# Two edits in a two-layer decoder step: probabilities scaled in place before a plain transpose in the prompt attention, and another order of VectorE's operations in the RWKV chunk stage

## The chip, the cores and the metric

The kernel runs on one core of a Trainium2 chip. The metric is the device time of one launch in microseconds (us). The changed kernel computes the same outputs from the same inputs as the kernel before. All data are float32.

## The reference, cut to what matters

One step of a decoder with two layers is computed for 512 new prompt tokens and for 8 sample tokens. Layer 0 is an RWKV-7 mixer with a mixture of experts; layer 1 is sparse attention with a mixture of experts. The two places that matter here are these.

In the RWKV mixer each of 16 heads keeps a 64 x 64 state `S` that every token updates:

```
sa = einsum('bhij,bhj->bhi', S, -kk_t)
S  = S * d_t[:, :, None, :] + sa[..., None] * (kk_t * a_t)[:, :, None, :] + v_t[..., None] * k_t[:, :, None, :]
o  = einsum('bhij,bhj->bhi', S, r_t)
```

In the attention every prompt query has three branches, compressed, selected and window, each a softmax times values; a gate per head and branch weighs them:

```
pr = masked_softmax(sc, mask);  o_branch = einsum('btgrs,bsgd->btgrd', pr, vblk)
o  = sum(gates * branches)
```

## The kernel before, in words

The program is a row of stages. Each stage writes one instruction list per engine, and the lists are tied by semaphores; between stages all engines meet. No planner orders the two stages of this case: the order on each engine is the order of the calls written there.

**The chunk stage (`rwkv_chunks`, 270 to 505 us)** works on 8 chunks of 64 tokens, all 16 heads at once (two heads per tile of 128 partitions, eight tiles). Within a chunk the token recurrence is solved by inverting a triangular 64 x 64 matrix per head in doubling levels: level by level TensorE forms `X` (join product), `T` and `TT`, VectorE adds them into `chunk.T` and `chunk.TT` (L1167), ScalarE copies `X`, `O`, `U` and others out, and GpSimd prepares the masked `join` tiles (L1121). Three chunks are in flight: in step `n` of the loop, chunk `n-1` gets its solution `U`, its outputs `O` and `O2` and its state change `Z`; chunk `n` gets levels 3 to 5; chunk `n+1` gets its score products `G` and `L` and levels 1 and 2. TensorE's products rotate through four banks (4 to 7) in the order of the list `made` (L831); a product can start only when the product four places before it has been taken out. So `Z` (L1029) goes into the bank that `L` had, and `L` is taken by `start`, VectorE's pair L1177 and L1179. `start_turned` is a second VectorE pair (L1171, L1173) that makes the start value of `chunk.TT`; only the level-1 product asks for it. `step_state` (L1186, L1188) adds `Z` into the state. VectorE also carries the state update of the 8 sample tokens, cut into pieces `sample(n, 0)` to `sample(n, 5)` (L1190 to L1221) that are put between the others; four quarters of eight pieces each are done in steps 1 to 6. Piece 5 of a quarter signals `stepped`, on which SyncE stores the new state and GpSimd forms the next outer product (L1140); SyncE then loads the quarter after next.

**The prompt attention stage (`prompt_attention`, 1187 to 1414 us)** has 8 head pairs `m` with 9 units each, 72 units `x`: one compressed unit (31 keys, all 512 queries), then two each (selected, window) for query tile `n` = 3, 0, 2, 1, with 128(n+1) keys. I call a pair's nine units a group. A unit passes through the engines so:

- `scores(x)`, TensorE: query times keys, negated, into two banks (one per head of the pair).
- `minima(x)`, VectorE: causal mask and row minimum (L2499).
- exponentials, ScalarE (L2443), into `prob[x % 4]`, with row sums.
- `weights(x)`, VectorE: gate over row sum, two small operations (L2521, L2523).
- GpSimd makes `diag[x % 4]`: the identity with each row scaled by that weight, one instruction per head (L2476). The compressed unit multiplies its probabilities in place instead (L2469).
- `turn(x)`, TensorE: `prob` times `diag` (L2394), one product per block of 128 keys and head: this transposes and scales at once. The compressed unit uses plain transposes (L2391).
- ScalarE copies head 0's result out of its bank (L2454), VectorE head 1's (L2538).
- `mix(x)`, TensorE: values times the transposed probabilities (L2412), summed over all units of the pair.

The order by step `x` is, on TensorE: `scores(x)`, `mix(x-5)`, `turn(x-3)`; on VectorE: `minima(x)`, `weights(x-1)`, copy of `x-3`; on ScalarE: exponentials of `x`, copy of `x-3`; on GpSimd one unit after another. There is one bank per head for the turned probabilities, so `turn(x)` waits for the copies of `x-1`.

Of the kernel before, what the change touches and what calls it, by code (L numbers as in the profile page):

```python
# [9 lines left out]
ALU = mybir.AluOpType  # L10
# [5 lines left out]
P = 128  # L16
# [755 lines left out]
def rwkv_chunks(c):  # L772

    nc, io = c.nc, c.io
# [54 lines left out]
    for n in range(-1, NCH + 1):  # L829
        A, B, last = (n if 0 <= n < NCH else None), (n + 1 if n + 1 < NCH else None), (n - 1 if n >= 1 else None)  # L830
# [4 lines left out]
    for name, n in made:  # L835
        if n is None:
            continue
        x = 4 if name in ("G", "BK") else turn % 4
# [9 lines left out]
    with c.stage("rwkv_chunks") as st:  # L848
# [294 lines left out]
        @block.vector  # L1143
        def _(dve):
            tt = nc.vector.tensor_tensor
            for x in range(6):
                dve.wait_ge(turned, x + 1)
                if x >= 4:
                    dve.wait_ge(rows_out[x % 4], 16)
                for k in range(2):  # L1150
                    nc.vector.tensor_copy(rows[x % 4][:, 512 * k:512 * k + 512],
                                          c.bank[2 * (x % 2) + k][0:NB, :]).then_inc(rows_moved, 1)
            nc.vector.memset(Z, 0.0).then_inc(state_ready, 1)
            dve.wait_ge(table_in, 16)

            def masks(n):
                produced(dve, "G", n)
                w = chunk[n]
                for q in range(2):
                    other = half[1 - q]  # L1160
                    tt(w.MT[other], both[q][other, :, CH:2 * CH], wide(const("before")[other]), ALU.mult)
                    dve.wait_ge(lt_ready, 2 * n + q + 1)
                    last = tt(w.reads[q], both[q][:, :, 0:CH], wide(const("upto")), ALU.mult)
                last.then_inc(took("G", n), 1)

            def add(name, n, dst):
                tt(dst, dst, produced(dve, name, n), ALU.add).then_inc(took(name, n), 1)  # L1167

            def start_turned(n):
                w = chunk[n]  # L1170
                tt(w.TT, w.LT, wide(const("join0")), ALU.mult)  # L1171
                dve.drain()
                tt(w.TT, w.TT, wide(const("ident64")), ALU.add).then_inc(start_ready, 1)  # L1173

            def start(n):
                w = chunk[n]
                tt(w.T, produced(dve, "L", n), wide(const("joinT0")), ALU.mult)  # L1177
                dve.drain()
                tt(w.T, w.T, wide(const("ident64")), ALU.add).then_inc(took("L", n), 1)  # L1179

            def add_second(first, second, n, dst):
                in_sbuf(dve, first, n)
                add(second, n, dst)

            def step_state(n):
                tt(Z, Z, produced(dve, "Z", n), ALU.add).then_inc(took("Z", n), 1)  # L1186
                dve.drain()
                tt(Z, Z, ends[:, :, n:n + 1].to_broadcast([P, KT, HD]), ALU.mult).then_inc(state_ready, 1)  # L1188

            def sample(n, place_in_step):  # L1190

                x, part = divmod(6 * (n - 1) + place_in_step, 8)
                if n < 1 or x >= 4:
                    return
                s = S[x % 2]
                if part == 0:
                    dve.wait_ge(vectors_in, 32)
                    dve.wait_ge(s_in[x % 2], 16 * (x // 2 + 1))
                    tt(t1, s, key(vec[:, 4, :]), ALU.mult)
                elif part == 1:  # L1200
                    dve.drain()
                    nc.vector.tensor_reduce(sa[:, 0:16], t1, AX.X, ALU.add)
                elif part == 2:
                    dve.drain()
                    tt(s, s, key(vec[:, 3, :]), ALU.mult)
                elif part == 3:
                    tt(t1, key(rate), val(sa[:, 0:16]), ALU.mult)
                elif part == 4:
                    dve.drain()
                    dve.wait_ge(outer, x + 1)  # L1210
                    tt(s, s, t2, ALU.add)
                elif part == 5:
                    dve.drain()
                    tt(s, s, t1, ALU.subtract)
                    dve.drain().then_inc(stepped, 1)
                elif part == 6:
                    tt(t1, s, key(vec[:, 0, :]), ALU.mult)
                else:
                    dve.drain()
                    nc.vector.tensor_reduce(o[:, 16 * x:16 * x + 16], t1, AX.X, ALU.add)  # L1220
                    dve.drain().then_inc(mixed, 1)  # L1221

            for n in range(-1, NCH + 1):
                A, B, before = 0 <= n < NCH, n + 1 < NCH, n >= 1
                w, nxt = chunk[n] if A else None, chunk[n + 1] if B else None
                if B:
                    masks(n + 1)
                if A:
                    add("T3", n, w.T)
                    add("TT3", n, w.TT)  # L1230
                if B:
                    start_turned(n + 1)
                sample(n, 0)
                if B:
                    start(n + 1)
                sample(n, 1)
                if before:
                    add_second("O", "O2", n - 1, r[:, :, chunk[n - 1].cols])
                    step_state(n - 1)
                sample(n, 2)  # L1240
                if A:
                    add("T4", n, w.T)
                    add("TT4", n, w.TT)
                sample(n, 3)
                if B:
                    add("T1", n + 1, nxt.T)
                    add("TT1", n + 1, nxt.TT)
                sample(n, 4)
                if A:
                    add("TT5", n, w.TT)  # L1250
                sample(n, 5)
                if A:
                    add_second("MV", "RHS", n, RHS)
                if B:
                    add("T2", n + 1, nxt.T)
                    add("TT2", n + 1, nxt.TT)
            dve.wait_ge(turned, 7)
            nc.vector.tensor_copy(r[:, :, TP:NT], c.bank[0][:, 0:NB * KT].rearrange("p (k b) -> p k b", b=NB))

# [1054 lines left out]
def prompt_attention(c):  # L2314


    nc, io = c.nc, c.io
# [6 lines left out]
    def area(n):  # L2324
        at[0] += n
        return work[:, at[0] - n:at[0]]

    masks, slide = area(hi - lo), area(TP)
    far, one = (masks[:, x * TT * NK:(x + 1) * TT * NK] for x in range(2))
    diag = [area(2 * P).rearrange("p (q t) -> p q t", q=2) for _ in range(4)]  # L2330
    shifted = area(2 * TT * NK)
    cmp_prob = [area(2 * TT * NK) for _ in range(2)]
    top, total, coef = area(16 * 8), area(16 * 8), area(16 * 8)
# [8 lines left out]
    width = lambda n: P * (n + 1)  # L2342
# [3 lines left out]
    with c.stage("prompt_attention") as st:  # L2346
# [17 lines left out]
        def _(pe):  # L2364
# [17 lines left out]
            def turn(x):  # L2382
                m, b, n = units[x]
                pe.wait_ge(scaled, x + 1)
                for q in range(2):
                    if x >= 1:
                        pe.wait_ge(turned_out[q], x)
                    if b == CMP:
                        p = eight(cmp_prob[m % 2])
                        for t in range(TT):  # L2390
                            last = tr(T[q][0:NK, P * t:P * t + P], p[:, TT * q + t, :], c.ident)  # L2391
                    else:
                        for s in range(n + 1):
                            last = mm(T[q][:, P * s:P * s + P], prob[x % 4][:, q, P * s:P * s + P],  # L2394
                                      diag[x % 4][:, q, :], start=True, stop=True)
                    last.then_inc(turned_in[q], 1)

            def mix(x):
# [63 lines left out]
        @block.gpsimd  # L2462
        def _(pool):
            for x in range(NU):
                m, b, n = units[x]
                pool.wait_ge(weighed, x + 1)
                if b == CMP:
                    p = eight(cmp_prob[m % 2])
                    nc.gpsimd.tensor_tensor(p, p, columns(coef, x).unsqueeze(2).to_broadcast([P, 2 * TT, NK]),  # L2469
                                            ALU.mult).then_inc(scaled, 1)  # L2470
                else:
                    if x >= 4:
                        for q in range(2):
                            pool.wait_ge(turned_in[q], x - 3)
                    for q in range(2):
                        last = nc.gpsimd.tensor_scalar(diag[x % 4][:, q, :], c.ident, columns(coef, x)[:, q:q + 1], None,  # L2476
                                                       ALU.mult)
                    last.then_inc(scaled, 1)

        @block.vector  # L2480
        def _(dve):
# [778 lines left out]
```

## Time and profile before

| | us |
|---|---|
| median of 3 runs (lowest, highest) | 2387.67 (2384.81, 2395.1) |
| the profiled execution | 2383.93 |
| its span, first to last instruction | 2382.1 |
| TensorE busy | 2121.1 (89% of the span) |
| VectorE busy | 906.4 (38%) |
| ScalarE busy | 552.0 (23%) |
| GpSimd busy | 555.2 (23%) |
| mean granted TensorE clock | 0.941 of full speed |

PE is TensorE's matmul side (a transpose is listed there too), PEld its weight loads, DVE is VectorE, ACT ScalarE, POOL GpSimd; a q behind the name means the engine's own queue (drains, issues). The end of a matmul in the profile is modelled and overlaps the next one, so the cost of a run of matmuls is read from its start to the start of what follows. A float32 product 128 wide is listed as two records, a transpose as one. Each row of time by window gives busy microseconds and the instruction count in brackets for each engine, then the granted clock.

### The profile page before, as it was taken

How to read it: one execution, taken by the hardware profiler on the slowest of the kernel's cores; microseconds unless marked ns; L12 is line 12 of the kernel's file. 1: busy time of each engine (PE TensorE's matmuls, PEld its weight loads, DVE VectorE, ACT ScalarE, POOL GpSimd, SP SyncE). 2: the span in 40 equal slices, each digit the busy share in tenths (PEclk: the TensorE clock that was granted, in tenths of full speed). 3: DMA queues.
4: the chain of work that ended last, by engine and by line, in shares of the span. 5: the costliest groups of instructions: out<-in, count | busy, mean ns of one | idle time of the engine just before them, and what ended most of it. 6: DMA issues, size and time to landing. Idle time of an engine off the chain costs nothing. (4 is left out here: it accounts for less than half of the span.)

```text
span 2382.1 us, 40027 instructions
## 1 busy us (share of the span) xinstructions
PE 2121.1 (89%) x16141; PEld 1357.3 (57%) x16141; DVE 906.4 (38%) x2028; ACT 552.0 (23%) x1183; POOL 555.2 (23%) x564
## 2 busy tenths in 40 slices
PE   7999889989789999799899975999998798899994
PEld 5778788967633333588766653544554466333333
DVE  8165367742312222321366642333433313122225
ACT  3231123330111111100045432333343201111110
POOL 0033132220032332121033325234220000323320
PEclk8999999998889999799989987999999888899997
DMA  4222210014469995512300016343436544699952
GB/s 117 90 62 62 106 78 30 23 43 134 190 255 374 376 388 229 180 53 85 83 1 2 2 44 212 142 155 128 142 142 196 159 140 184 260 367 373 389 232 113
DMA packets 176278, 377.64 MB, mean 159 GB/s; under 512 B 44981, under 2 KB 109045, under 8 KB 150094
## 3 DMA queue, kind: packets, MB, share of 16 engines
q1 hardware_dynamic: 135326, 314.76, 36.0%
q0 software_dynamic: 37888, 50.70, 6.4%
q10 hardware_dynamic: 2880, 9.62, 1.0%
q8 instruction: 129, 2.11, 0.4%
q14 instruction: 55, 0.45, 0.1%
HBM read 467.29 MB, written 47.88 MB: 216 GB/s over the span
## 5 line engine op out<-in xcount | busy, mean ns | idle before, releaser
L1674 PE MATMUL banks<-slots,work 128*64 128x512 f32 x1536 | 342.3, 598 | 0.9 <-DMA slots<-in_moe_wup,overflow_weight_rows 0.8
L2915 PE MATMUL banks<-slots 128*128 128x508 f32 x512 | 242.7, 599 | 17.5 <-ACT slots L3009 17.5
L1674 PEld LDWEIGHTS banks<-slots,work 128*64 128x64 f32 x1536 | 106.4, 137 | 203.1 <-issue 200.6
L3009 DVE COPY slots<-banks 64x256 f32<-64x256 f32 x256 | 108.1, 422 | 211.1 <-PE banks L2855 208.6
L2826 POOL DMA_INDIRECT slots<-in_cache_kv,work x128 | 129.8, 1014 | 220.3 <-PE banks L2855 169.3
L1700 PE MATMUL banks<-slots,work 128*64 128x512 f32 x768 | 175.3, 598 | 3.6 <-DVE work L1961 3.6
L563 PE MATMUL banks<-slots,work 128*128 128x260 f32 x768 | 173.8, 385 | 0.0
L563 PEld LDWEIGHTS banks<-slots,work 128*128 128x128 f32 x768 | 144.5, 190 | 28.0 <-issue 6.6
L1951 DVE SCALAR_TENSOR_TENSOR work<-banks,job_lists,work 128x256 f32<-128x256 f32 x48 | 32.2, 671 | 311.7 <-ACT work L1760 311.7
L2118 PE MATMUL banks<-slots,work 128*128 128x260 f32 x640 | 148.3, 391 | 2.8 <-POOL work L2100 2.8
L3009 ACT COPY slots<-banks 64x256 f32<-64x256 f32 x256 | 93.9, 367 | 231.2 <-PE banks L2855 229.0
L2915 PEld LDWEIGHTS banks<-slots 128*128 128x128 f32 x512 | 88.3, 191 | 91.3 <-issue 71.0
L2118 PEld LDWEIGHTS banks<-slots,work 128*128 128x128 f32 x640 | 123.3, 195 | 22.6 <-POOL work L2100 3.0
L1760 ACT ACTIVATE work<-banks,job_lists 128x256 f32<-128x256 f32 x48 | 22.9, 476 | 464.9 <-PE banks L1674 464.9
L1969 DVE TENSOR_SCALAR work<-banks,job_lists 128x512 f32<-128x512 f32 x96 | 67.7, 746 | 162.9 <-PE banks L1700 162.9
L1563 POOL DMA_INDIRECT expert_result_rows<-work,job_lists x48 | 48.5, 1010 | 332.6 <-DVEq L1970 328.3
L1600 PE MATMUL banks<-slots,work 128*128 128x260 f32 x512 | 120.4, 395 | 1.7 <-DMA work<-in_nsa_wo 1.0
L2855 PEld LDWEIGHTS banks<-base_constants,slots 128*128 128x128 f32 x512 | 66.0, 146 | 96.9 <-issue 71.8
L1600 PEld LDWEIGHTS banks<-slots,work 128*128 128x128 f32 x512 | 98.7, 195 | 22.6 <-issue 5.0
L2855 PE MATMUL banks<-base_constants,slots 128*128 128x128 f32 x512 | 81.0, 283 | 31.0 <-DMA slots<-in_cache_kv,work 31.0
L1700 PEld LDWEIGHTS banks<-slots,work 128*64 128x64 f32 x768 | 51.3, 136 | 94.5 <-issue 94.5
L1121 POOL TENSOR_TENSOR work<-work,small 128x512 f32<-128x512 f32 x40 | 52.4, 1309 | 215.8 <-PE banks L933 141.2
(523 smaller groups left out, 3198.2 us busy)
## 6 DMA issues: line engine op xcount, KB each, us to landing
slots<-in_moe_wgate SPq DMA_DIRECT2D x32, 2048.0 KB
slots<-in_moe_wup SPq DMA_DIRECT2D x32, 2048.0 KB
slots<-in_moe_wdown SPq DMA_DIRECT2D x32, 2048.0 KB
slots<-in_cache_kv SPq DMA_DIRECT2D x128, 256.0 KB, 3.2
slots<-expert_result_rows SPq DMA_DIRECT2D x8, 1024.0 KB, 7.9
slots<-o_sample_win SPq DMA_DIRECT2D x8, 1024.0 KB, 16.1
o_sample_win<-in_cache_win SPq DMA_DIRECT2D x1, 8176.0 KB
work<-in_w_kv SPq DMA_DIRECT2D x12, 512.0 KB
```

The source lines that it names most:

```text
L563: last = nc.tensor.matmul(out[:, s, :], ring[n % 4][:, k, :], src[:, k, HALF * s:HALF * s + HALF], start=(k == 0), stop=(k == KT - 1))
L1121: nc.gpsimd.tensor_tensor(chunk[n].join, chunk[n].LT, wide(const(f"join{level}")), ALU.mult).then_inc(joined, 1)
L1563: nc.gpsimd.indirect_dma_start(out=c.expert_rows, out_offset=bass.IndirectOffsetOnAxis(ap=c.job_lists[:, order[q], 1:2], axis=0), in_=y[q ...
L1600: last = mm(c.pair[m % 2][:, s, :], ring[m % 4][:, k, :], src[:, k, HALF * s:HALF * s + HALF], start=(k == 0), stop=(k == KT - 1))
L1674: last = mm(c.bank[v][SEAT * j:SEAT * j + SEAT, :], xt[v][:, k, SEAT * j:SEAT * j + SEAT], weights.gate_up_of[2 * s + j][:, k], start=(k = ...
L1700: last = mm(c.bank[5 + a][SEAT * j:SEAT * j + SEAT, :], ht[v][:, f, SEAT * j:SEAT * j + SEAT], weights.down_of[2 * s + j][:, f, 512 * a:51 ...
L1969: ts(y[v][:, 512 * a:512 * a + 512], c.bank[5 + a], share[:, order[q], 2:3], None, ALU.mult)
L2118: last = mm(c.pair[m % 2][:, s, :], ring[m % 4][:, k, :], h[:, k, HALF * s:HALF * s + HALF], start=(k == 0), stop=(k == KT - 1))
L2826: nc.gpsimd.indirect_dma_start(out=dst, out_offset=None, in_=cache, in_offset=bass.IndirectOffsetOnAxis(ap=index, axis=0), bounds_check=NP ...
L2855: last = tr(bank[:, 2 * P * g + P * a:2 * P * g + P * a + P], s.cmp[d][:, a, RW * v + P * g:RW * v + P * g + P], c.ident)
L2915: last = mm(H[v][:, 0:KVH * NCMP_S], s.w1[:, v, j, :], s.xt[v][:, :, j % 8, j // 8:j // 8 + NCMP_S], start=(j == 0), stop=(j == 15))
L3009: last = copy(s.xt[v][HD * a:HD * a + HD, q:KVH:2, :, 16 * d:16 * d + 16], src[HD * q:HD * q + HD, a])
```

## The change

In the chunk stage VectorE's calls in a step are put in another order. `start` comes before `start_turned`; the sum of `O2` comes between them, `step_state` behind them; and the sample pieces move back, the last behind the two level-2 sums. The operations are the same.

In the attention stage `diag` is gone. GpSimd multiplies `prob[x % 4]` in place by the two weights, one `tensor_tensor` for both heads over 2 x 128(n+1) columns, the weight being broadcast along the columns; TensorE then uses a plain transpose. GpSimd's two waits on `turned_in` go with `diag`.

```diff
@@ rwkv_chunks, VectorE, step n
                 if B:
-                    start_turned(n + 1)
-                sample(n, 0)
-                if B:
                     start(n + 1)
-                sample(n, 1)
                 if before:
                     add_second("O", "O2", n - 1, r[:, :, chunk[n - 1].cols])
+                if B:
+                    start_turned(n + 1)
+                if before:
                     step_state(n - 1)
-                sample(n, 2)
+                sample(n, 0)
                 if A:
                     add("T4", n, w.T)
                     add("TT4", n, w.TT)
-                sample(n, 3)
+                sample(n, 1)
+                sample(n, 2)
                 if B:
                     add("T1", n + 1, nxt.T)
                     add("TT1", n + 1, nxt.TT)
-                sample(n, 4)
+                sample(n, 3)
                 if A:
                     add("TT5", n, w.TT)
-                sample(n, 5)
+                sample(n, 4)
                 if A:
                     add_second("MV", "RHS", n, RHS)
                 if B:
                     add("T2", n + 1, nxt.T)
                     add("TT2", n + 1, nxt.TT)
+                sample(n, 5)
@@ prompt_attention
-    diag = [area(2 * P).rearrange("p (q t) -> p q t", q=2) for _ in range(4)]
@@ TensorE, turn(x)
-                            last = mm(T[q][:, P * s:P * s + P], prob[x % 4][:, q, P * s:P * s + P],
-                                      diag[x % 4][:, q, :], start=True, stop=True)
+                            last = tr(T[q][:, P * s:P * s + P], prob[x % 4][:, q, P * s:P * s + P], c.ident)
@@ GpSimd
-                    if x >= 4:
-                        for q in range(2):
-                            pool.wait_ge(turned_in[q], x - 3)
-                    for q in range(2):
-                        last = nc.gpsimd.tensor_scalar(diag[x % 4][:, q, :], c.ident, columns(coef, x)[:, q:q + 1], None,
-                                                       ALU.mult)
-                    last.then_inc(scaled, 1)
+                    p = prob[x % 4][:, :, 0:width(n)]
+                    nc.gpsimd.tensor_tensor(p, p, columns(coef, x)[:, 0:2].unsqueeze(2).to_broadcast([P, 2, width(n)]),
+                                            ALU.mult).then_inc(scaled, 1)
```

## Rows read from the trace of the kernel before

**Rows 1.** Busy time by window, the two stages: window, length, PE, PEld, DVE, ACT, POOL, clock, DMA.
```profile
270.00:505.00 235.00, 207.99 (x6152) 201.20 (x6152) 152.26 (x203) 68.77 (x112) 59.85 (x44) 0.97 0.16 58
1187.00:1414.00 227.00, 211.29 (x1760) 152.73 (x1760) 142.09 (x536) 110.67 (x344) 80.73 (x136) 0.96 0.01 1
```

**Rows 2.** Waits, chunk stage: waiter, releaser, total us, times, longest us.
```profile
PE banks L1029 <- DVE work L1179: 13.0, 6, 2.3
...
PE banks L933 <- DVE work L1179: 3.7, 1, 3.7
```

**Rows 3.** Timeline of VectorE, one chunk step: start us, us, instruction [idle before].
```profile
351.31 0.68 DVE L1171 TENSOR_TENSOR slots<-work,small 128x512 f32<-128x512 f32 x1
...
353.81 0.68 DVE L1177 TENSOR_TENSOR work<-banks,small 128x512 f32<-128x512 f32 x1
354.57 1.00 DVE L1179 TENSOR_TENSOR work<-work,small 128x512 f32<-128x512 f32 x1
...
375.07 0.69 DVE L1161 TENSOR_TENSOR slots<-banks,small 64x512 f32<-64x512 f32 x1 [3.17 <-PE banks L959]
```

**Rows 4.** Timeline of TensorE in the same step.
```profile
352.45 1.15 PE L933 MATMUL banks<-work 64*64 64x64 f32 x32
355.71 1.15 PE L1029 MATMUL banks<-slots 128*64 128x64 f32 x32 [2.11 <-DVE work L1179]
```

**Rows 5.** Timeline of GpSimd, a little before it.
```profile
342.63 1.90 POOL L1140 TENSOR_TENSOR slots<-keep 128x1024 f32<-128x1024 f32 x1 [1.19 <-DVEq L1215]
345.66 1.27 POOL L1121 TENSOR_TENSOR work<-work,small 128x512 f32<-128x512 f32 x1 [1.13 <-PE banks L933]
```

**Rows 6.** Busy time by window, one group of the attention stage.
```profile
1281.80:1308.86 27.06, 25.50 (x220) 18.55 (x221) 17.74 (x67) 13.80 (x44) 10.09 (x17) 1.00 0.01 2
```

**Rows 7.** Timeline of TensorE at the start of that group.
```profile
1281.80 1.03 PE L2391 MATMUL banks<-base_constants,work 128*31 128x128 f32 x8 [1.57 <-ACT slots L2454]
1282.76 0.49 PE L2378 MATMUL banks<-slots 64*128 64x128 f32 x4
...
1283.77 2.05 PE L2394 MATMUL banks<-work,slots 128*128 128x128 f32 x16
1285.75 0.92 PE L2378 MATMUL banks<-slots 64*128 64x384 f32 x4
```

**Rows 8.** Timeline of TensorE, eight full transposes in another stage.
```profile
2245.50 1.09 PE L1662 MATMUL banks<-base_constants,work 128*128 128x128 f32 x8
2246.52 3.65 PE L1700 MATMUL banks<-slots,work 128*64 128x512 f32 x16
```

**Rows 9.** VectorE's waits, one group: waiter, releaser, total us, times, longest.
```profile
DVE slots L2538 <- PE banks L2394: 3.5, 5, 1.3
DVE banks L2499 <- PE banks L2378: 1.1, 5, 0.3
...
DVE work L2490 <- PE banks L2375: 0.9, 1, 0.9
...
DVE slots L2538 <- PE banks L2412: 0.2, 1, 0.2
```

**Rows 10.** GpSimd's groups by form: line, shapes, count, busy us, mean ns, idle.
```profile
L2476 POOL TENSOR_SCALAR work<-base_constants,work 128x128 f32<-128x128 f32 x128 | 75.9, 605 | 110.0 <-DVEq L2524 110.0
L1121 POOL TENSOR_TENSOR work<-work,small 128x512 f32<-128x512 f32 x40 | 52.4, 1309 | 215.8 <-PE banks L933 141.2 <-ACT work L1093 74.6
L2100 POOL TENSOR_TENSOR work<-work,parameters 128x1024 f32<-128x1024 f32 x20 | 37.8, 1897 | 133.0 <-DMA work<-in_w_kv 68.5 <-DMA work<-in_nsa_wqg 64.5
```

**Rows 11.** Busy time by window, stretches with transposes, sample stage.
```profile
1854.40:1860.10 5.70, 5.67 (x24) 4.65 (x24) 2.08 (x3) 1.17 (x2) 0.00 (x0) 0.50 0.77 236
...
1861.50:1863.20 1.70, 0.01 (x3) 0.00 (x0) 1.44 (x3) 0.00 (x0) 0.00 (x0) 1.00 0.81 247
1863.40:1866.00 2.60, 2.45 (x23) 1.45 (x25) 1.02 (x6) 0.59 (x1) 0.00 (x0) 0.61 0.78 247
1868.00:1886.00 18.00, 14.22 (x126) 8.33 (x118) 8.09 (x15) 6.28 (x13) 0.00 (x0) 1.00 0.67 213
```

## The prediction, made before the changed kernel was run

> **What bounds the kernel now.** I first read the busy time of the two stages by window [rows 1]. TensorE is busy 207.99 of 235 us in the chunk stage and 211.29 of 227 us in the attention stage, so in both a change is worth what it takes out of TensorE's list or out of the gaps in it. Next came the waits of the chunk stage [rows 2]: 13.0 us, six waits of 2.3 us at most, stand before the state change `Z` (L1029), and one of 3.7 us before a join product; the releaser of all seven is L1179, the second half of `start`. The timelines show why [rows 3, 4]: `Z` needs the bank of `L`, VectorE takes `L` in L1177 and L1179, and it reaches them 2.50 us after it began `start_turned` (353.81 against 351.31), with a sample piece in between. In the attention stage I read one group of nine units: it lasts 27.06 us, of which TensorE is busy 25.50 [rows 6]; the rest is one wait of 1.57 us for ScalarE's copy [rows 7]. VectorE's waits in the same group come to 7.2 us in six rows, from 3.5 to 0.2 [rows 9]; half of that is VectorE waiting for the products with `diag`.
>
> **Chunk stage.** Nothing is added or removed; TensorE's list keeps its order. `start` now follows the sums of level 3 directly, so L1177 can begin at 351.31, where L1171 did, and the pair ends some 1.8 us later (354.57 + 1.00 - 353.81), at about 353.1. TensorE would have begun `Z` at 355.71 - 2.11 = 353.60 [rows 4]. The six waits go whole: 13.0 us, in six steps of eight. What is late next I looked for product by product, by the rule that each takes the bank of the product four places before: `O2` is taken out before `start_turned`, in time for `T4`; the `Z` sum now comes 1.5 us behind it, in time for `X1`, two products later; `T4`'s sum has one sample piece ahead of it instead of three. The start value of `TT`, which moves back, is asked for only at level 1, some 7 us later. The last sample piece moves behind the two level-2 sums, into the 3.17 us in which VectorE waits for the next `G` [rows 3]; a piece of 1.2 to 1.7 us fits. Where that is piece 5 of a quarter, `stepped` comes up to 2 us later, and with it SyncE's store of the state, the load behind that store, and GpSimd's outer product. In GpSimd's queue the next `join` stands behind that product: after today's 1.90 us product it still waits 1.13 us for TensorE [rows 5], so at most about 1 us of one join could come late, and that join is used several us later; the loaded quarter is read nine pieces on. I cost these at nothing; if a cover fails, a step loses up to 1 us, 6 in all. In the first step `start` comes ahead by one VectorE pair, so 1.4 of the 3.7 us go [rows 2]. At most all of it goes. I take 13.0 + 1.4 = 14.4; bounds 8 (all covers fail) and 17.
>
> **Attention stage, TensorE.** Eight products with `diag` take 1285.75 - 1283.77 = 1.98 us, 0.248 each; eight transposes take 1282.76 - 1281.80 = 0.96 us, 0.120 each, though with narrow operands [rows 7]. Eight full 128 x 128 ones take 2246.52 - 2245.50 = 1.02, 0.128 each [rows 8]. A group has 40 products; with a little more for the short bursts of two, some 0.26 each, 10.4 us become 40 x 0.12 to 0.128 = 5.0. TensorE's own work falls from 25.5 to about 20.1 us a group, 5.4 less.
>
> **Attention stage, who sets the pace then.** VectorE without any wait needs 27.06 - 7.2 = 19.9 us, as much as TensorE, and ScalarE 13.8 plus drains. Two engines of 20 us that hand a unit back and forth don't overlap fully. So I ask which of VectorE's waits go. Those on the products (3.5 us, five waits) and those on the scores (1.1, five) shrink to the hand-over; the row of 0.2 us [rows 9] is nearly that alone, so I leave 0.15 for each of ten and 4.6 - 1.5 = 3.1 us go. The wait on the compressed turn, about 1 us, stays: TensorE comes to it 1.57 us too early already [rows 7], since ScalarE's exponentials of the unit before stand in front of the copy that frees the bank, and nothing there gets shorter. The wait on the compressed scores (0.9) stays for the most part, as those follow the longest run of work on TensorE. Walking one group through the four orders with the durations of its timeline, I come to 23.5 us, 3.6 less. The floor is that all waits but hand-overs go: 15 waits, 2.2 us, 22.1 a group, 5.0 less. I take 3.6, near the 3.1: 8 x 3.6 = 28.8. At the end no new scores follow, TensorE alone sets the pace and the last group gives 5 instead of 3.6: 30 us in all; bounds 22 and 42.
>
> **Attention stage, GpSimd.** The trace has no in-place product by a column weight at these widths in this stage. The nearest of its kind, in place with one value spread along columns, took 1897 ns for 1024 columns; one with two full operands took 1309 for 512, that is 2.6 us for 1024; the `diag` pair took 2 x 605 = 1.21 [rows 10]. So the widest unit goes from 1.21 to between 1.9 and 2.6 us; I take 1.9. In my walk the tightest unit is the first of tile 3: its weights are ready about 3.5 us before TensorE can turn it, so even 2.6 is hidden; beyond 3.5 every excess shows. Per group GpSimd has 5120 columns, 9.5 to 13.1 us, against 16 x 0.605 = 9.7 now. It slows VectorE only where both read tiles in SBUF: L1179 took 1.00 us beside it [rows 3]; here that is the compressed unit's softmax, some tenths a group, inside the bounds.
>
> **A page that speaks against it.** After a wait TensorE's clock stood at 0.50, the 1.2 GHz level, through 24 transposes back to back; right behind them it was granted in full, and a later stretch of 18 us with many transposes, TensorE busy 14.22, kept 1.00 [rows 11]. The Trainium skill, TensorE: Matmul & The Clock Gate, Part 4: PE-mode transpose, says that a transpose doesn't count as busy for the clock gate, and gives about 275 ns for one in a kernel. By 275 ns TensorE would lose nothing here, and the sum would be the chunk stage's alone, 2373 us. The rows disagree with both statements, save for the 24.
>
> **Sum.** 14.4 + 30 = 44.4 us. On the profiled execution of 2383.93 that is 2339.5; the median of the runs is 3.7 higher, 2387.67, and I forecast for it: 2387.67 - 44.4 = 2343. The forecast's own range, gains of 32 to 57 (the bounds add to 30 and 59, which needs both ends at once), is 2331 to 2356.
>
> **Rivals.**
> - *TensorE stays the bound.* VectorE waits less than I leave it; a group then takes TensorE's 20.1 plus the 1.57 wait, 21.7. For it: VectorE is busy 17.74 only [rows 6]. Against: its drains and hand-overs aren't in that. 8 x 5.4 = 43, with 14.4 a gain of 57: 2330.
> - *The clock falls once a group.* TensorE is busy 20.1 of 23.5 us, and around the compressed turn its wait grows from 1.57 to over 2 us, followed by transposes. For it: behind a gap of 1.70 us the clock fell to 0.61 [rows 11]. Against: six gaps of 2.1 to 2.3 us in the chunk stage [rows 2] stand in full-clock stretches. Price: some 5.7 us at the low level [rows 11], of which half is lost and 0.4 is slack: 2.5 a group, 20 in all: 2363.
> - *Slower: the low level stays.* If transposes hold the clock at 1.2 GHz, TensorE's group takes twice 20.1, 40 us, 13 more than now; eight groups cost 104, less 14.4: 2477. It decides from 44.4 / (40 - 23.5), about three groups, on. Against: at the low level TensorE is dense, and dense work brought the clock back each time [rows 11]. That page's rule would make this the outcome.
> - *The transposes come no earlier.* GpSimd's product takes over 3.5 us, twice its row, and the attention stage keeps its time: 2373, the chunk stage's gain alone. For it only that GpSimd and VectorE meet in SBUF.
>
> **Chances.** Forecast 0.66, TensorE stays the bound 0.12, clock once a group 0.12, late product 0.06, low level 0.04. Leaving one in ten on either side, the range runs from the second to beyond the third case: 2324 to 2366. What a measurement of this kernel tells from no change is about 0.5%, 12 us. The late product with a weak chunk stage, and a mild form of the low level, could end there: 0.05. Faster 0.91, slower 0.04.
>
> **What would show it.** Right: no row of `Z` waiting for L1179; chunk steps shorter by 2.1 us; transposes at 0.12 to 0.13 us in bursts of eight; groups of 23 to 24 us between compressed turns, VectorE's waits on L2394 gone and its waits on the compressed unit kept; GpSimd's widest product near 1.9 us; clock 1.00. Wrong: a new wait on TensorE before `X1`, `T2` or `U`, waits of transposes on GpSimd, a clock below 1.00 inside a group, or a group under 22 or over 25 us.

## The result, and the profile after

The changed kernel took 2350.39 us (median of four runs, 2347.98 to 2356.15) beside 2389.99 us for the kernel before (2384.81 to 2395.1): a ratio of 0.9845, interval 0.9818 to 0.9871. Measured again, beside other runs of the kernel before, it was 0.9865 (0.9843 to 0.9886). So the change is worth 32 to 40 us; the forecast was 44.4.

I split the span at the first TensorE instruction of each stage:

| us | before | changed |
|---|---|---|
| up to the chunk stage | 262.4 | 264.5 |
| chunk stage | 243.1 | 223.1 |
| stages between | 682.0 | 682.1 |
| attention stage | 226.5 | 211.4 |
| stages behind it | 968.1 | 968.2 |
| the profiled execution, its span | 2383.93, 2382.1 | 2351.53, 2349.3 |

The chunk stage gave 20.0 us (forecast 14.4), the attention 15.1 (forecast 30). The first line is time by engine in the whole span, as on the page of the changed kernel.

```profile
PE 2090.0 (89%) x15821; PEld 1317.8 (56%) x15821; DVE 912.9 (39%) x2028; ACT 552.2 (24%) x1183; POOL 561.7 (24%) x500
```

TensorE's busy time fell by 31.1 us from 2121.1, nearly the whole gain in span; its share stayed at 89%.

**Chunk stage.** The waits of TensorE between the first and the last `Z` of the changed kernel (waiter, releaser, total us, times, longest):

```profile
PE banks L933 <- ACT work L1080: 1.6, 2, 0.9
PE banks L933 <- issue: 0.9, 1, 0.9
```

The 13.0 us on L1179 [rows 2] are gone and nothing stands in their place. One steady step, TensorE's timeline (start us, us, instruction, [idle before]) from one `G` product (L959) to the next:

```profile
340.25 2.06 PE L959 MATMUL banks<-slots 64*128 64x128 f32 x32
...
347.19 1.15 PE L933 MATMUL banks<-work 64*64 64x64 f32 x32
348.27 1.15 PE L1029 MATMUL banks<-slots 128*64 128x64 f32 x32
...
365.06 1.16 PE L959 MATMUL banks<-slots 64*128 64x128 f32 x16
```

VectorE in the same step:

```profile
346.05 0.68 DVE L1177 TENSOR_TENSOR work<-banks,small 128x512 f32<-128x512 f32 x1
346.80 0.69 DVE L1179 TENSOR_TENSOR work<-work,small 128x512 f32<-128x512 f32 x1
347.41 0.68 DVE L1167 TENSOR_TENSOR slots<-slots,banks 128x512 f32<-128x512 f32 x1
348.01 0.68 DVE L1171 TENSOR_TENSOR slots<-work,small 128x512 f32<-128x512 f32 x1
348.77 1.61 DVE L1173 TENSOR_TENSOR slots<-slots,small 128x512 f32<-128x512 f32 x1
...
364.04 1.21 DVE L1207 TENSOR_TENSOR slots<-slots 128x1024 f32<-128x1024 f32 x1
```

`start` now ends at 347.5, before `Z` begins at 348.27; in [rows 4] `Z` stood 2.11 us idle. L1179 takes 0.69 us instead of the 1.00 of [rows 3]; L1173 is now the one that runs beside GpSimd, and takes 1.61 (GpSimd's timeline):

```profile
348.43 1.40 POOL L1121 TENSOR_TENSOR work<-work,small 128x512 f32<-128x512 f32 x1 [2.97 <-PE banks L933]
```

The same step by window, kernel before and then changed (window, length, PE, PEld, DVE, ACT, POOL, clock, DMA):

```profile
346.50:373.96 27.46, 25.35 (x772) 24.65 (x770) 21.20 (x27) 8.60 (x14) 6.42 (x6) 1.00 0.08 23
```

```profile
340.25:365.06 24.81, 24.81 (x773) 24.22 (x769) 22.17 (x28) 8.60 (x15) 8.32 (x6) 1.00 0.13 47
```

TensorE is busy 24.81 of 24.81 us: the step has no gap left.

**Attention stage.** The two stages and two groups of the changed kernel by window (the rows of before are [rows 1, 6]), and then stretches of 1 to 4 us around one compressed turn:

```profile
265.00:488.00 223.00, 209.01 (x6202) 200.77 (x6200) 162.79 (x215) 69.23 (x113) 61.65 (x44) 0.99 0.18 64
1169.50:1381.00 211.50, 185.62 (x1440) 117.66 (x1440) 144.86 (x536) 110.67 (x344) 85.11 (x72) 0.89 0.01 1
1257.64:1282.95 25.31, 22.40 (x181) 14.20 (x182) 18.04 (x68) 13.81 (x44) 10.64 (x10) 0.93 0.01 2
1282.95:1307.07 24.12, 20.89 (x180) 13.24 (x181) 17.93 (x68) 13.80 (x44) 10.64 (x10) 0.96 0.00 1
...
1254.00:1257.00 3.00, 1.65 (x16) 0.93 (x15) 2.62 (x12) 1.45 (x4) 1.15 (x2) 1.00 0.01 3
1257.00:1258.00 1.00, 0.36 (x2) 0.35 (x3) 0.80 (x4) 0.88 (x5) 0.99 (x1) 0.79 0.00 0
1258.00:1261.00 3.00, 3.00 (x20) 2.10 (x17) 1.29 (x6) 0.81 (x4) 1.89 (x1) 0.50 0.00 0
1261.00:1265.00 4.00, 4.00 (x28) 2.21 (x24) 2.49 (x9) 2.03 (x8) 0.71 (x2) 1.00 0.02 4
```

Read down the clock column. The stage as a whole ran at 0.89, against 0.96 before [rows 1]. TensorE was at full clock up to 1257 us, fell to 0.50, the 1.2 GHz level, behind the wait, worked 3 us without a gap there, and was granted 1.00 again. Its timeline over the same stretch:

```profile
1253.84 0.80 PE L2394 MATMUL banks<-base_constants,slots 128*128 128x128 f32 x4 [0.77 <-ACT slots L2453]
1254.57 0.49 PE L2378 MATMUL banks<-slots 64*128 64x128 f32 x4
1254.99 0.66 PE L2411 MATMUL banks<-slots 128*64 128x128 f32 x8
1257.64 1.88 PE L2391 MATMUL banks<-base_constants,work 128*31 128x128 f32 x8 [1.99 <-ACT slots L2453]
1259.45 0.80 PE L2378 MATMUL banks<-slots 64*128 64x128 f32 x4
...
1264.02 1.09 PE L2394 MATMUL banks<-base_constants,slots 128*128 128x128 f32 x8
1265.04 0.92 PE L2378 MATMUL banks<-slots 64*128 64x384 f32 x4
```

The eight compressed transposes take 1.88 us instead of the 1.03 of [rows 7]. Back at full clock the plain transposes cost what was forecast: eight in 1265.04 - 1264.02 = 1.02 us. From one compressed turn to the next the groups take 27.40 (the first), 25.29, 26.48, 25.31, 24.12, 26.22 and 26.89 us; the one of 24.12 is the only one whose compressed turn (1282.95 us) ran whole at full clock, though the waits before it were the same, 0.76 and 1.99 us. Before they took 31.42 (the first) and then 27.06 to 27.29. Who is late is seen on ScalarE:

```profile
1255.52 0.69 ACT L2442 ACTIVATE slots<-banks,work 128x512 f32<-128x512 f32 x1 [1.82 <-DVEq L2496]
...
1256.20 0.68 ACT L2442 ACTIVATE slots<-banks,work 128x512 f32<-128x512 f32 x1
...
1257.12 0.37 ACT L2453 COPY slots<-banks 128x256 f32<-128x256 f32 x1
```

The copy at 1257.12 frees the bank that the compressed turn needs. What it copies was done before 1255 (the x4 transposes above), but ScalarE first waits 1.82 us for the minima of a later unit and then does two exponentials.

### The profile page after: what moved, and what is told of

Same layout as the page of the kernel before. It is cut to its first block and busy times, and to the rows that moved or that the text cites. A ratio compares the mean times of both kernels' runs of the same rounds, so it can differ in the third digit from the quotient of the medians.

```text
span 2349.3 us, 39260 instructions
## 1 busy us (share of the span) xinstructions
PE 2090.0 (89%) x15821; PEld 1317.8 (56%) x15821; DVE 912.9 (39%) x2028; ACT 552.2 (24%) x1183; POOL 561.7 (24%) x500
## 5 line engine op out<-in xcount | busy, mean ns | idle before, releaser
L563 PE MATMUL banks<-slots,work 128*128 128x260 f32 x768 | 173.8, 385 | 0.0
L2119 PE MATMUL banks<-slots,work 128*128 128x260 f32 x640 | 145.3, 386 | 2.5 <-POOL work L2101 2.5
L1601 PE MATMUL banks<-slots,work 128*128 128x260 f32 x512 | 118.6, 391 | 1.0 <-DMA work<-in_nsa_wo 0.5
L2472 POOL TENSOR_TENSOR slots<-slots,work 128x1024 f32<-128x1024 f32 (+3 forms) x64 | 80.3, 1254 | 92.8 <-DVEq L2519 91.6
## 6 DMA issues: line engine op xcount, KB each, us to landing
slots<-o_sample_win SPq DMA_DIRECT2D x8, 1024.0 KB, 14.4
```

Source lines behind the costliest of these rows:

```text
L563: last = nc.tensor.matmul(out[:, s, :], ring[n % 4][:, k, :], src[:, k, HALF * s:HALF * s + HALF], start=(k == 0), stop=(k == KT - 1))
L1601: last = mm(c.pair[m % 2][:, s, :], ring[m % 4][:, k, :], src[:, k, HALF * s:HALF * s + HALF], start=(k == 0), stop=(k == KT - 1))
L2119: last = mm(c.pair[m % 2][:, s, :], ring[m % 4][:, k, :], h[:, k, HALF * s:HALF * s + HALF], start=(k == 0), stop=(k == KT - 1))
L2472: nc.gpsimd.tensor_tensor(p, p, columns(coef, x)[:, 0:2].unsqueeze(2).to_broadcast([P, 2, width(n)]), ALU.mult).then_inc(scaled, 1)
```

## The experiments

The median of each kernel and its ratio to the kernel before on the same chip, with the 95% interval; then lengths from its profile in us. A group is the distance of two compressed turns in the middle of the stage.

| kernel | us (runs) | ratio | chunk stage | attention | group |
|---|---|---|---|---|---|
| changed | 2350.39 (4) | 0.9845 [0.9818, 0.9871] | 223.1 | 211.4 | 24.1 to 26.9 |
| both_again, the same | 2353.39 (5) | 0.9865 [0.9843, 0.9886] | 226.4 | 213.4 | 25.3 to 26.6 |
| chunk_only | 2370.55 (4) | 0.9936 [0.9914, 0.9958] | 227.2 | 226.3 | 27.07 |
| chunk_again, the same | 2368.21 (6) | 0.9930 [0.9910, 0.9949] | 226.5 | 226.3 | 27.07 |
| start_only | 2389.30 (10) | 1.0003 [0.9983, 1.0022] | 251.0 | 226.5 | 27.07 |
| attn_only | 2371.79 (8) | 0.9943 [0.9927, 0.9960] | 245.1 | 213.6 | 25.3 to 26.7 |
| product_ident | 2364.84 (4) | 0.9924 [0.9906, 0.9942] | 221.6 | 226.3 | 27.07 |
| fill_products | 2341.78 (4) | 0.9822 [0.9805, 0.9839] | 226.6 | 198.2 | 23.71 |
| fill_transposes | 2334.27 (4) | 0.9786 [0.9748, 0.9824] | 225.5 | 198.0 | 23.71 |
| copy_first | 2332.89 (4) | 0.9777 [0.9737, 0.9817] | 225.7 | 197.2 | 22.99 |
| copy_first_all | 2333.83 (4) | 0.9775 [0.9739, 0.9811] | 226.4 | 190.6 | 22.41 |
| best | 2327.39 (5) | 0.9761 [0.9744, 0.9778] | 225.6 | 187.8 | 22.43 |
| before_copy_first | 2377.16 (10) | 0.9978 [0.9966, 0.9989] | 247.6 | 215.4 | 25.67 |

**Each edit alone.** The kernel before with one half of the diff each: `chunk_only` has VectorE's new order, `attn_only` the in-place product and the plain transposes.

> Only VectorE's new order in the chunk stage; the attention stage as before. If the two edits add, as I hold: the chunk stage some 20 us shorter from its first transposes to the next stage's first product (243.1 before), steps of 24.8 us, attention 226.5 as before, about 2370 us, ratio 0.9915. Rival, that a good part of the 20 us was the first steps' chance (instruction fetch, clock): 14 to 16 us, 2374.

> Only the attention edit; the chunk stage as before. If the edits add: attention 211 us instead of 226.5, about 2373 us, ratio 0.9935, the clock falling in most groups (compressed turn 1.9 us long instead of 1.03). Rival, that the clock falls because of something the chunk edit shifts: full clock in every group, 24.1 us each, attention 203 us, 2365.

The chunk edit gave 14.4 us of median (10 to 21 by its interval), the forecast's term. The attention edit gave 13.1 (10 to 17), less than half of its 30, and its clock in the stage was low:

```profile
1201.00:1390.00 189.00, 166.34 (x1286) 106.10 (x1288) 131.32 (x490) 100.39 (x314) 79.47 (x67) 0.89 0.00 1
```

So the missing part lies in the attention edit itself and not in how the two meet. The ratios of the halves multiply to 0.988, while both together had given 0.9845; the next two runs ask whether that difference is real.

> The changed kernel a second time, beside the kernel with the chunk edit alone and the kernel before, on one chip. The two edits alone gave 0.9936 and 0.9943, product 0.9879, and both together 0.9845 [0.9818, 0.9871] on another chip. If the edits simply add, the ratio here is 0.988, some 28 us under the kernel before, and the 39.6 us of the first comparison were large by the scatter of its four runs. If they help each other (the chunk stage gains 20 us when both are in, as one trace showed, instead of 14), it is 0.9845 again, 37 us.

> The chunk edit alone, a second time. Theory: 14.4 us as in the prediction, ratio 0.994, chunk stage at 223 to 227 us. Rival (the edit is worth 20 us, as the trace with both edits has it): 0.9915.

On one chip the chunk edit gave 17.0 us, both gave 31.8, and so the attention edit 14.8. The halves add, within their intervals. What scatters is the beginning of the chunk stage: from its first instruction to the first `Z` it took 64.6, 66.8 and 70.8 us in three kernels with the old order and 57.6 to 63.0 in the ten runs with the whole new one. In there stand stalls of up to 4.2 us at products of L933 (the line of the join and level products), at other places in each run, for which the profile shows no releaser, and a clock between 0.84 and 0.97. From the first `Z` to the last those ten agree at 161.6 to 162.0 us, against 176.4 before.

**Is it the move of `start` alone?** The kernel before, with only `start` put ahead of `start_turned`:

```diff
                 if B:
+                    start(n + 1)
                     start_turned(n + 1)
                 sample(n, 0)
-                if B:
-                    start(n + 1)
                 sample(n, 1)
```

> The kernel before with one thing of the chunk edit: start goes ahead of start_turned, all sample pieces, the O2 sum and step_state stay in their order behind both. If the place of start is the whole of it: no wait of Z for L1179, chunk steps of 24.8 us, chunk stage 224 to 228 us, about 2370 us, like chunk_only. Rival, that the sample pieces ahead of the sums bring new waits once TensorE is 2.6 us a step earlier: steps of 25.5 us or more and waits of T4 or X1 on VectorE's sums.

The median didn't move. `Z` no longer waits, but a product behind it does (waits of TensorE, then its timeline and the window behind that wait, then VectorE's timeline):

```profile
PE banks L933 <- DVE slots L1167: 16.4, 6, 2.9
```

```profile
357.24 4.36 PE L933 MATMUL banks<-work 64*64 64x64 f32 x96 [2.89 <-DVE slots L1167]
```

```profile
358.50:361.90 3.40, 3.40 (x65) 3.28 (x60) 3.31 (x4) 0.26 (x1) 0.21 (x1) 0.50 0.20 77
```

```profile
352.63 2.30 DVE L1217 TENSOR_TENSOR slots<-slots,keep 128x1024 f32<-128x1024 f32 x1
355.00 1.22 DVE L1220 TENSOR_REDUCE slots<-slots 128x16 f32<-128x1024 f32 x1
356.41 0.69 DVE L1167 TENSOR_TENSOR slots<-slots,banks 128x512 f32<-128x512 f32 x1 [0.19 <-issue]
```

`T4` takes the bank of `O2`, and the sum of `O2` (L1167 at 356.41) stands behind two sample pieces. One of these now meets GpSimd's join at 352.28 to 353.84 and takes 2.30 us instead of 1.22. The 13.0 us of waiting have become 16.4. The clock fell too: behind the three waits of 2.89 us it stood at 0.50, behind the three of 2.45 to 2.62 us it didn't fall. From the first `Z` to the last this profile took 187.0 us, against 176.4 before. What pays is the whole order: each product's taker in the order in which TensorE asks for the banks.

**What in the attention edit gives the gain?** The changed kernel with the in-place product kept, but TensorE multiplying by the identity instead of transposing:

```diff
-   last = tr(T[q][:, P * s:P * s + P], prob[x % 4][:, q, P * s:P * s + P], c.ident)
+   last = mm(T[q][:, P * s:P * s + P], prob[x % 4][:, q, P * s:P * s + P], c.ident, start=True, stop=True)
```

> The changed kernel, but TensorE turns the scaled probabilities by a product with the identity instead of a transpose: TensorE has the work of before, GpSimd the work of after. If TensorE's list sets the pace: groups of 27.1 us, the compressed turn waiting 1.6 us, clock 1.00, attention 226 us, 2368 us in all. Rival, that GpSimd's one instruction instead of two is part of the gain: groups under 26.5 us.

The group is back at the length, the busy time and the clock of [rows 6]:

```profile
1260.95:1288.02 27.07, 25.50 (x221) 18.55 (x221) 18.11 (x68) 13.81 (x44) 10.64 (x10) 1.00 0.01 2
```

The time is that of the chunk edit alone, within the intervals (0.9924 and 0.9936). The gain of the attention edit is TensorE's shorter list; the other instruction on GpSimd gives and takes nothing.

**Does the clock take the missing half?** The changed kernel with work that nothing reads put into TensorE's gap before each compressed turn, written to the bank of `O` that the group is about to use: six float32 products of ones, or twelve transposes of the identity.

```diff
+                if b == CMP:
+                    if m >= 2:
+                        pe.wait_ge(moved, m - 1)
+                    for i in range(6):
+                        mm(O[m % 2][:, 0:P], c.ones, c.ones, start=True, stop=True)
```

> The changed kernel with six idle products (ones times ones, 128 wide, 0.25 us each at full clock) put before the compressed turn, into the sum bank that is free then; they fill 1.5 of the 1.99 us for which TensorE waits there. If the fallen clock is what ate the gain: clock 1.00 in every group, compressed turn 1.03 us, groups of 24.1 us, attention about 203 us, 2342 us. Rival, that ScalarE's and VectorE's chain sets the groups and the low clock costs nothing: groups of 25.3 to 26.8 as in the changed kernel, 2350 us.

> As fill_products, but the wait before the compressed turn is filled with twelve transposes of the identity (0.12 to 0.13 us each, again 1.5 us) in place of six products. If a transpose holds the clock as a product does: clock 1.00 in every group, groups of 23.7 us, attention 198 us, 2342 us. Rival, the rule of the notes that transposes don't count as activity: the clock falls in most groups as in the changed kernel, groups of 25.3 to 26.8, attention 211, 2350 us.

With products in the gap (timeline of TensorE, then one group by window):

```profile
1254.59 1.60 PE L2389 MATMUL banks<-base_constants 128*128 128x128 f32 x12
1256.56 1.06 PE L2396 MATMUL banks<-base_constants,work 128*31 128x128 f32 x8 [0.36 <-ACT slots L2458]
```

```profile
1232.84:1256.56 23.72, 22.43 (x193) 14.66 (x193) 17.93 (x68) 13.82 (x44) 10.64 (x10) 1.00 0.01 2
```

With transposes in it:

```profile
1229.20:1252.91 23.71, 22.36 (x193) 14.54 (x193) 17.92 (x68) 13.81 (x44) 10.63 (x10) 1.00 0.01 2
```

Adding work made the kernel faster: the clock stays at 1.00, the groups fall to 23.71 us, and the stage to 198 us, 28.3 under the 226.5 of before. The forecast's walk had said 23.5 and 30. So 13.2 of the 15 us missing are the clock. The medians were taken on other chips than that of the first comparison, but 0.9822 and 0.9786 lie under both ratios of the changed kernel, and clear of the interval of the second. Transposes serve as well as products. The Trainium skill, TensorE: Matmul & The Clock Gate, Part 4: PE-mode transpose, says that a transpose doesn't count as busy in the same way and that the full clock doesn't engage for it; the rows of this run, 1.00 with transposes in the gap, disagree.

**Is the gap itself to be had?** In the changed kernel ScalarE's copy of `x-3` stands behind the exponentials of `x`. Here the copies come first, in two units of each group (`copy_first`) or in all (`copy_first_all`):

```diff
-            for x in range(NU + 3):
+            def exponentials(x):
...
+            def copy_out(x):
...
+            for x in range(NU + 3):
+                order = (copy_out, exponentials) if x % PER in (1, 2) else (exponentials, copy_out)
+                for work_of in order:
+                    work_of(x)
```

> The changed kernel with ScalarE's order turned round in the two units of tile 3 of each pair: the copy of the unit three before goes ahead of the exponentials, so that TensorE need not wait for the exponentials at the compressed turn. If ScalarE's order makes the gap: the waits of 0.77 and 1.99 us before the turns go to under 0.6 us, the clock stays at 1.00 with no filler, groups of about 22.8 us, attention 191 us, 2333 us. Rival, that the turned rows come late to ScalarE and hold up the exponentials: groups of 24 us or more and waits of the scores on ScalarE.

> The same turned round for every unit. If the copies always have their rows before the exponentials are due: groups of 22.5 us or less, 2331 us. Rival: in the small units (tiles 0 to 2) the rows come later than the minima, the exponentials wait for TensorE's turn, and groups are 23.5 us or longer than with the two units alone.

One group by window, `copy_first` and then `copy_first_all`:

```profile
1232.06:1255.05 22.99, 21.07 (x183) 13.17 (x181) 17.95 (x68) 13.91 (x44) 10.63 (x9) 1.00 0.00 1
1233.16:1255.57 22.41, 21.15 (x183) 13.14 (x181) 17.94 (x68) 13.44 (x44) 10.62 (x9) 1.00 0.01 1
```

With the copies first everywhere a group takes 22.41 us at full clock without any filler, and VectorE's waits in it come to 2.2 us: 1.5 that the profile puts down to issue, 0.5 and 0.2. That is close to the forecast's floor of 22.1, in which VectorE alone sets the pace; TensorE, busy 21.15 us of it, isn't far behind. Only the first group stayed long, 27.1 us (28.8 in `copy_first`, whose stage took 197.2 us mostly for that, where I had expected 191): its TensorE was at 0.50 from 1178 to beyond 1190 us. The medians don't tell the two orders apart, 2332.89 and 2333.83, though the stage is 6.6 us shorter in the second profile: what lies behind the stage took 963.4 and 967.1 us there, and between 962.7 and 969.4 in all the profiles here.

**The two open ends.** `best` is `copy_first_all` with twelve transposes of the identity before the first compressed turn alone; `before_copy_first` is the kernel before, both edits undone, with the copies first.

> The changed kernel with ScalarE's copies put ahead of its exponentials in every unit, and with twelve transposes of the identity that nothing reads, written into the first bank of O ahead of the first compressed turn alone, where TensorE waits. Theory (the clock of the first group is lost in that one gap, and transposes fill it as well as products): the first group falls from 28.2 us (27.1 + 1.07) to about 24.5 us, the others stay at 22.4, the attention stage takes about 187 us instead of 190.6, and the time is some 3 to 4 us under that of the version with the copies first, near 2330 us, a ratio near 0.976. Rival (the first group is long because its pipeline is filling, not for the clock): it stays at 27 to 28 us or grows by the twelve transposes, and the stage takes 190 to 193 us.

> The kernel before (both edits undone) with ScalarE's copies put ahead of its exponentials in every unit. Theory (with the diagonal products TensorE sets the pace, so that an earlier copy is worth only the 1.57 us that TensorE waits once a group): groups of about 25.5 us instead of 27.06, the attention stage at about 214 us instead of 226.5, 2376 us, a ratio near 0.995, clock 1.00. Rival (the order is worth as much without the plain transposes as with them, some 3 us a group): groups under 24.5 us, a ratio under 0.991. Third possibility (the order is worth nothing here): 27.07 us a group and a ratio of 1.000.

The first rows are `best` around its first compressed turn and in a later group, the last is a group of `before_copy_first`:

```profile
1227.76:1250.19 22.43, 21.18 (x183) 13.15 (x181) 17.96 (x68) 13.45 (x44) 10.62 (x9) 1.00 0.01 2
1181.00:1185.30 4.30, 4.30 (x22) 3.65 (x21) 2.76 (x12) 2.23 (x7) 2.69 (x3) 0.50 0.01 2
1185.30:1188.00 2.70, 2.70 (x19) 1.75 (x20) 2.32 (x9) 1.78 (x9) 1.78 (x2) 0.95 0.00 0
```

```profile
1260.25:1285.92 25.67, 25.64 (x222) 18.48 (x220) 17.76 (x67) 13.20 (x44) 10.05 (x17) 1.00 0.01 2
```

With the transposes at the start of the stage the clock is back, at 0.95, in the row from 1185.3, and the first group takes 21.9 us instead of 27.1. (The 28.2 and 24.5 of the expectation were counted to the second half of the next compressed turn, 1.07 us later; on that count it came to 23.0.) Not all of this is gain: the transposes put off the first compressed turn, which begins 11.0 us behind the stage's first instruction instead of 8.7. `best`, at 2327.39, beats both kernels: 0.9761 of before. Its lead over `copy_first_all` isn't settled by the medians, whose intervals overlap; the stage was 2.8 us shorter in the profile. In `before_copy_first` the order of the copies is worth 1.4 us a group and no more: TensorE is busy 25.64 of 25.67 us and sets the pace alone. The stage was 11.1 us shorter, but the median only 5.1 (3 to 8 by its interval), where some 12 were expected; the chunk stage, which the edit doesn't touch, was 4.5 us longer in this profile. With plain transposes the same order took the groups from 24.1 to 26.9 down to 22.4.

## Why the prediction was right and where it failed

*Chunk stage: right.* The wait on L1179 was the whole cost of the old order, every cover that I had named held, and no product waits for a later taker. The first step's wait fell from 3.73 to 2.36 us, the 1.4 forecast. The term was a little small: from the first `Z` to the last the stage lost 14.5 us, while five of the six waits (10.9 us) lie in there. A step shortened by 2.65 us, of which 2.11 is the wait; the rest is TensorE's own list, 25.35 us before and 24.81 now. Besides, the kernel before ran 3.4 us at the low level behind the first `Z`, as shown below. Why products behind a wait cost a little more at full clock I didn't test. The chunk stage's 20.0 in the first profile is this and the scatter of its beginning.

*Transposes and GpSimd: right, but for the size of TensorE's saving.* Eight full transposes take 1.02 us, as the row of another stage had it. The widest product on GpSimd takes 1894 ns, the lower of the two bounds, and the widths below follow it (changed kernel, by form: line, shapes, count, busy us, mean ns, idle):

```profile
L2472 POOL TENSOR_TENSOR slots<-slots,work 128x1024 f32<-128x1024 f32 x16 | 30.3, 1894 | 15.5 <-DVEq L2519 14.5
L2472 POOL TENSOR_TENSOR slots<-slots,work 128x768 f32<-128x768 f32 x16 | 23.5, 1468 | 20.6 <-DVEq L2519 20.6
L2472 POOL TENSOR_TENSOR slots<-slots,work 128x512 f32<-128x512 f32 x16 | 16.7, 1042 | 21.7 <-DVEq L2519 21.6
L2472 POOL TENSOR_TENSOR slots<-slots,work 128x256 f32<-128x256 f32 x16 | 9.8, 614 | 35.1 <-DVEq L2519 35.0
```

TensorE's work in a group at full clock is 21.07 and 21.15 us in the two rows with the copies first, and not the 20.1 forecast: of the 25.5 us 4.4 went, where the sum had 5.4. Part of the difference is the short bursts, which the sum priced at 0.12 to 0.128 us a transpose like the long ones: a pair takes 0.37 us, 0.185 each (1290.69 to 1291.06 in the changed kernel). The late product didn't happen: TensorE's products waited 0.2 us for GpSimd in the whole stage.

*The walk: right, under a condition.* Groups of 23.5 us were forecast; 23.71 came once the clock was held, though TensorE's list was 1.0 us longer than the walk had it.

*The clock: the step that failed.* The sum took 1.00 for granted, though it said itself that the wait before the compressed turn would grow to over 2 us, among transposes. That is what happened (0.77 and then 1.99 us of waiting), and the clock fell in nearly every group. This stood among the rivals at 2.5 us a group, which makes groups of 26.0; those behind the first took 24.1 to 26.9, 25.7 in the mean; its chance of 0.12 was far too low. The counter-evidence was misread: of the six gaps of 2.1 to 2.3 us in the chunk stage [rows 2] five stand in full-clock stretches, but behind the first one the clock fell (kernel before, TensorE's timeline and the window behind it):

```profile
326.98 1.19 PE L1029 MATMUL banks<-slots 128*64 128x64 f32 x32 [2.11 <-DVE work L1179]
```

```profile
328.00:331.40 3.40, 3.40 (x73) 3.30 (x70) 3.22 (x5) 1.16 (x2) 0.00 (x0) 0.50 0.02 5
```

So such gaps bring the clock down at times: behind one of six here, three of six in `start_only`, and six of seven compressed turns in the changed kernel. What decides between two like gaps these runs don't show; at 1282.95 us the same waits left it at 1.00.

*The sum: right by two errors of opposite sign.* The attention gave 15 us less than its term, the first profile's chunk stage 5.6 more. On the median that made 2350, inside the forecast's own range, and so near to it by luck; the second comparison puts the gain at 32, its lower end. The low level for good and the slower kernel that it would have made didn't come.

## What to carry to other kernels

Where TensorE's list is cut, look at what the time saved becomes: a wider gap before the same late release can cost the clock, and then part of the saving is paid back at half speed. Ask first why the release is late; here it was an order on ScalarE that cost 1.4 us a group while TensorE was the bound, and 1.7 to 4.5, the clock's share included, when it no longer was. When a rotation of banks ties two engines, order all the takers as the banks are asked for: moving one of them only hands the wait to the next.

## What the runs showed of the hardware

- Twelve transposes in a gap of 2 us held the granted clock at 1.00 as six float32 products did (groups of 23.71 us both), and twelve at the start of the stage brought the first group from 27.1 to 21.9 us: the clock was back by 1185.3 us, without them it stood at 0.50 to beyond 1190.
- A wait of TensorE of 2 to 3 us can cost it the full clock, and need not: 0.50 behind 2.11 us in the kernel before (328.0 to 331.4) and behind 2.89 us in `start_only` (358.5 to 361.9), 1.00 behind the other five waits of the former.
- A VectorE operation with both operands in SBUF slows by about twice beside a GpSimd product: 1.61 against 0.69 us (L1173), 2.30 against 1.22 (L1217). I had priced that at some tenths a group in the attention stage; in `start_only` it fell on the critical path, 1.08 us in a wait of 2.89.
